# Updating the samples' recurrent states one stage later, from a second read of them

## The chip, the cores and the metric

The kernel runs on the 8 cores of one Trainium2 chip. No core waits for another: each works on half of one prompt (2048 positions and a 256-position run-up) and on 16 of the 128 samples. The time is that of the slowest core, in microseconds (us) on the device, and what is told of it is the median of several executions.

## The reference, cut to what matters

Two layers of a decoder are computed for prompts and samples, with shared weights. Layer 0 is windowed attention beside a gated mixer, layer 1 is the HGRN2 recurrence, and each is followed by a SwiGLU feed-forward. For a sample (one new token) layer 1 has a stored state of 128x128 for each of 8 heads:

```
f = lb + (1.0 - lb) * jax.nn.sigmoid(fl)
...
S = exp(log f)[..., None] * S + einsum('bhsd,bhse->bhde', 1 - f, v)    # the new state, an output
o = einsum('bhtd,bhde->bhte', q, S)                                    # what the layer goes on with
```

The output o can be had from the old state and a few small products, so the new state is needed only as an output of the kernel: for 16 samples and 8 heads, 8.4 MB in float32 per core.

## The kernel before, in words

The 18 blocks of 128 positions of a core are cut into four groups, called st0 to st3 (A, B, C and Dd in the plan). The 16 samples ride along with st2. A group goes through `l0` (layer 0's mixers), `f0` (its feed-forward), `l1` (the recurrence) and `f1` (the last feed-forward). The plan runs them in phases of two streams side by side, one group's mixers beside another's feed-forward:

```
order = [[(0, "l0", A)], [(1, "f0", A), (0, "l0", B)], [(1, "f0", B), (0, "l1", A)], [(1, "f1", A), (0, "l1", B)],
         [(1, "f1", B), (0, "l0", C)], [(1, "f0", C), (0, "l0", Dd)], [(1, "f0", Dd), (0, "l1", C)], [(1, "f1", C), (0, "l1", Dd)], [(1, "f1", Dd)]]
```

Three of these are spoken of below. **Phase 6** is `l1` of st2 with the samples, beside `f0` of st3. **Phase 7** is `l1` of st3 beside `f1` of st2. **Phase 8** is `f1` of st3 alone. In the profile of before they run from about 1075, 1310 and 1537 us.

Nobody writes the order of the instructions by hand. `P.step` names the engine (or the engines, where two could do it), the function and its arguments. A planner then sets one fixed queue per engine from a cost for each step, a due time (the phase and how far TensorE has come in it, moved by `lead`) and the buffers' lifetimes. On the chip each engine works its queue strictly in order and waits on semaphores. DMA issues stand in the queues too: weights on GpSimd (`wt<-wall`, `wt<-wsc`, L1907 and L1905), inputs and states on SyncE (`X<-sin`, L1963), outputs on ScalarE (`sts<-X`, L1291, and `y<-X`).

Buffers are tiles of pools, and an instruction that takes one waits for the end of the last user of its slot: `X` has 12 slots of 512 KB (residual blocks, and states of 8 samples), `wt` 10, `hb` 3, `bank` the 8 banks of PSUM, of which the stream of the feed-forward may hold 4.

For each head h of the samples phase 6 does this in `scan_s`. `load_state` (SyncE, twice, 8 samples each) reads the old state into an `X` tile. `old_s` (TensorE, L972) multiplies it by the queries. `vd` (L1808, on VectorE or GpSimd, whichever the planner takes) spreads the values over a diagonal, and `new_s` (TensorE, L982, four times) makes the added part of the new state from it in a bank. `decay_s` (GpSimd, L1867, four times) multiplies the tile by f. `add_state_s` (VectorE, L1678, four times) adds the bank to it. `put_state_s` (ScalarE's queue) writes it out. The rest of `scan_s` (`dot_out_s`, `vo_s`, `y_norm_s`, `y2_s`, L1685 to L1705, and `y_t_s`, L989) makes the samples' outputs.

## Time and profile before

| | |
|---|---|
| median of 3 runs | 1663.92 us (1663.13 to 1664.88) |
| the profiled execution's own time | 1668.34 us |
| its span on the slowest core (core 3) | 1666.8 us |
| spans of the 8 cores | 1660.0 to 1666.8 us |
| TensorE busy in the span | 1590.0 us (95%) |
| VectorE, ScalarE, GpSimd busy | 60%, 37%, 28% |

The span is from the first to the last instruction of a core; the execution's own time holds 1.5 us more. The profiled execution was 4.4 us over the median of the runs shown. A busy engine in the profile is one with an instruction under way; idle time is put down to what ended it.

### The profile page before, as it was taken

The numbers are of one execution on the slowest core, as the hardware profiler recorded it, in microseconds if no ns is written. First come the engines' busy times: TensorE is split into PE (matmuls) and PEld (weight loads), VectorE is DVE, ScalarE is ACT, GpSimd is POOL, SyncE is SP. The second block draws the span as 40 slices with busy tenths as digits, with TensorE's granted clock in tenths as the row PEclk, the third lists the DMA queues.
The fourth block names the chain that finished last, engine by engine and source line by source line (L and its number), as shares of the span: only waits on it lengthen the run. The fifth ranks groups of instructions, "written<-read, shape, count | busy, mean of one in ns | idle before, by whom it ended". The sixth has DMA issues, their size and how long they took to land.

```text
span 1666.8 us, 34261 instructions; the slowest of 8 cores (1660.0 to 1666.8 us)
## 1 busy us (share of the span) xinstructions
PE 1590.0 (95%) x11831; PEld 979.0 (59%) x11831; DVE 1000.4 (60%) x2123; ACT 622.1 (37%) x1162; POOL 459.6 (28%) x779
## 2 busy tenths in 40 slices
...
GB/s 195 185 96 135 128 173 181 172 121 136 187 121 179 169 143 193 172 203 236 187 198 215 153 193 159 214 143 206 179 183 214 159 143 140 126 157 203 141 161 73
DMA packets 77992, 278.07 MB, mean 167 GB/s; under 512 B 8848, under 2 KB 10544, under 8 KB 77792
## 3 DMA queue, kind: packets, MB, share of 16 engines
...
## 4 chain that ended last, share of the span: by engine, by line
PE 84%; DMA 4%; DVE 4%; issue 3%; POOL 3%; ACT 2%; SPq 0%; DVEq 0%; POOLq 0%; ACTq 0%
PE bank L672 44%; PE bank L660 28%; PE bank L899 5%; DMA wt<-wall 2%; DMA X<-xin 2%; POOL st L1818 1%; PE bank L637 1%; PE bank L738 1%; DMA X<-sin 1%; DVE hT L1312 1%; POOL wt L1907 1%; DVE p L1564 0%; PE bank L666 0%; PE bank L952 0%; PE bank L748 0%
## 5 line engine op out<-in xcount | busy, mean ns | idle before, releaser
L672 PE MATMUL bank<-hT,wt 128*128 128x320 bf16 (+3 forms) x5184 | 828.2, 316 | 8.0 <-DVE hT L1312 4.2
L672 PEld LDWEIGHTS bank<-hT,wt 128*128 128x128 bf16 x5184 | 500.4, 98 | 277.3 <-issue 22.6
L1907 POOL DMA_DIRECT2D wt<-wall x272 | 155.1, 572 | 619.3 <-PE bank L672 348.7
L660 PE MATMUL bank<-wt,af 128*128 128x512 bf16 x1452 | 324.0, 379 | 0.9 <-DVE af L1521 0.9
L1174 ACT ACTIVATE ft<-bank 128x320 f32<-128x320 f32 (+3 forms) x264 | 122.4, 465 | 396.5 <-PE bank L672 389.1
L1509 DVE SCALAR_TENSOR_TENSOR ft<-ft,bank 128x320 f32<-128x320 f32 (+3 forms) x264 | 137.4, 522 | 190.3 <-ACT ft L1174 189.7
L660 PEld LDWEIGHTS bank<-wt,af 128*128 128x128 bf16 x1452 | 140.1, 98 | 162.0 <-issue 2.1
L1503 DVE SCALAR_TENSOR_TENSOR X<-bank,X 128x512 f32<-128x512 f32 (+1 forms) x140 | 93.1, 666 | 149.6 <-PE bank L660 147.8
L1521 DVE TENSOR_TENSOR af<-ft,bank 128x320 bf16<-128x320 f32 (+3 forms) x264 | 137.6, 522 | 57.5 <-PE bank L672 38.9
L1905 POOL DMA_DIRECT2D wt<-wsc x124 | 69.7, 564 | 256.5 <-PE bank L672 163.0
L1119 ACT ACTIVATE hb<-X 128x1024 bf16<-128x1024 f32 x72 | 73.3, 1018 | 174.7 <-PE bank L637 101.0
L1818 POOL TENSOR_TENSOR st<-st,mhalf 128x1 f32<-128x1 f32 (+5 forms) x153 | 129.3, 845 | 23.7 <-POOL st L1815 1.6
L899 PE MATMUL bank<-wt,hT 128*128 128x256 bf16 x1056 | 127.3, 275 | 1.5 <-DVE hT L1312 1.5
L660 PE MATMUL bank<-wt,aTm 128*128 128x512 bf16 x528 | 123.7, 384 | 0.7 <-POOL aTm L1800 0.5
L899 PEld LDWEIGHTS bank<-wt,hT 128*128 128x128 bf16 x1056 | 102.8, 98 | 18.2 <-issue 2.5
L1815 POOL TENSOR_SCALAR st<-st 128x1 f32<-128x1 f32 (+5 forms) x153 | 36.4, 238 | 225.8 <-ACT hb L1119 98.0
L1312 DVE TENSOR_TENSOR hT<-bank,par_sb 128x1024 bf16<-128x1024 bf16 x68 | 80.8, 1218 | 15.7 <-PE bank L637 15.5
L660 PE MATMUL bank<-wt,hT 128*128 128x512 bf16 (+3 forms) x440 | 87.4, 351 | 0.6 <-DVE hT L1312 0.6
L660 PEld LDWEIGHTS bank<-wt,aTm 128*128 128x128 bf16 x528 | 51.7, 99 | 59.4 <-issue 4.3
L637 PE MATMUL bank<-identB,hb 128*128 128x128 bf16 x544 | 41.9, 232 | 37.7 <-DVE hb L1011 23.3
L1494 DVE TENSOR_TENSOR X<-bank,X 128x512 f32<-128x512 f32 (+1 forms) x70 | 46.7, 668 | 49.2 <-PE bank L660 49.1
L660 PEld LDWEIGHTS bank<-wt,hT 128*128 128x128 bf16 (+1 forms) x440 | 42.8, 101 | 33.9 <-issue 2.1
...
## 6 DMA issues: line engine op xcount, KB each, us to landing
wt<-wall POOLq DMA_DIRECT2D x252, 512.0 KB, 10.5
wt<-wsc POOLq DMA_DIRECT2D x112, 512.0 KB, 6.0
wsc<-wt SPq DMA_DIRECT2D x52, 512.0 KB, 9.8
X<-xin SPq DMA_DIRECT2D x18, 512.0 KB, 10.2
y<-X ACTq DMA_DIRECT2D x16, 512.0 KB, 9.2
X<-sin SPq DMA_DIRECT2D x16, 512.0 KB, 9.0
sts<-X ACTq DMA_DIRECT2D x16, 512.0 KB, 6.7
...
```

The costliest lines, as they stand in the source:

```text
L660: i = self.e.matmul(out, lhsT=src(k)[:, st.sl(blk)], rhs=wsel(k), start=(k == 0), stop=(k == nk - 1))
L672: i = self.e.matmul(out, lhsT=w.ap[:, w0 + k * 128:w0 + k * 128 + 128], rhs=h[:, k, lo:lo + n], start=(k == 0), stop=(k == 7))
L899: r = self.e.matmul(b.ap[:, i * 256:(i + 1) * 256], lhsT=h[:, k, st.sl(blk)], rhs=w.ap[:, k * 256:(k + 1) * 256], start=(k == 0), stop=(k ...
L1119: self.e.activation(out=hb.ap[:, 0:c], in_=x.ap[:, 0:c], func=AF.Square, scale=1.0 / 32.0, accum_out=s.ap[:, 0:1]).then_inc(*self.up("sums ...
L1174: self.e.activation(out=t.ap[:, 0:n], in_=b.ap[:, 0:n], func=AF.Tanh, scale=0.5).then_inc(*self.up("tg", st.i, l, j, ti))
L1312: self.e.tensor_tensor(out=self.K.hT[st.par][:, :, st.sl(blk)], in0=b.bf[:, 0:1024].rearrange("p (k n) -> p k n", k=8), in1=gain.unsqueeze ...
L1503: self.e.scalar_tensor_tensor(out=xs, in0=b.ap[:, 0:wd], scalar=0.5, in1=xs, op0=ALU.mult, op1=ALU.add).then_inc(*self.up("rd", l, kg, hal ...
L1509: self.e.scalar_tensor_tensor(out=t.ap[:, 0:n], in0=t.ap[:, 0:n], scalar=1.0, in1=b.ap[:, 0:n], op0=ALU.add, op1=ALU.mult).then_inc(*self. ...
L1521: self.e.tensor_tensor(out=a.ap[:, lo:lo + n], in0=t.ap[:, 0:n], in1=b.ap[:, 0:n], op=ALU.mult).then_inc(*self.up("ac", st.i, l, j, ti))
L1818: self.e.tensor_tensor(out=t.ap[0:rw, o:o + n], in0=t.ap[0:rw, i:i + n], in1=self.K.mhalf[0:rw, 0:n], op=ALU.pow).then_inc(*self.up(*done))
L1905: self.e.dma_start(out=b.ap[:, 0:cols], in_=K.wsc[K.WIDX[name]][:, 0:cols]).then_inc(*self.land(b, "w", name, si))
L1907: self.e.dma_start(out=b.ap[:, 0:cols], in_=K.wall[K.WIDX[name]][:, 0:cols]).then_inc(*self.land(b, "w", name, si))
```

## The change

For the samples the reading of the old state and its updating are parted. In phase 6 `load_state` and `old_s` stay, and the tile is free after `old_s`. What the update needs later (f, the keys' rows, the values) is kept in a new pool `sk` of 8 tiles, one per head, that lies over the tables `Tb` and `WsT`, of which layer 0 of st3 is the last user. `v_keep`, a small copy, is new. The update of a head, `update_s`, reads the state a second time (`load_state_again`) and then does the old steps `vd`, `new_s`, `decay_s`, `add_state_s` and `put_state_s`. Heads 0 to 3 are updated in phase 7, one per pair of heads of st3's recurrence, and heads 4 to 7 in phase 8. `vd` now also waits for the second read.

```diff
@@ load_state, load_state_again @@
-        b = self.take("X", ("Sin", h, q), [("ss_out", h, q)])
+        b = self.take("X", ("Sin", h, q), [("oldS", h, q)])
...
+    def load_state_again(self, h, q, gate):
+        b = self.take("X", ("Sup", h, q), [("ss_out", h, q)])
+        self.wait_clear(b)
+        self.wait_ge(*self.at(*gate))
+        self.e.dma_start(out=b.ap.rearrange("p (n e) -> p n e", n=8), in_=self.K.sin_d[h, :, 8 * q:8 * q + 8, :]).then_inc(*self.land(b, "Sup", h, q))
@@ f_s @@
+        sk = self.take("sk", ("sk", h), [(x, h, q, z) for x in ("decS", "newS") for q in range(2) for z in range(2)] + [("vd", h)])
+        self.wait_clear(sk)
+        self.wait_each([("p", x, g, kb) for x in STAGES[3].body for g in range(2) for kb in range(2)])
+        self.wait_each([("mix", x) for x in STAGES[3].body])
@@ v_keep, vd @@
+        self.e.tensor_copy(out=self.tile("sk", h).bf[:, 160:288], in_=v5[:, 4, hs]).then_inc(*self.up("vk", h))
...
-        self.wait_ge(*self.at("vce", 2, h // 2, gi))
+        self.wait_ge(*self.at("vk", h))
+        self.wait_ge(*self.at("Sup", h, 0))
@@ decay_s @@
-        self.wait_ge(*self.at("oldS", h, q))
+        self.wait_ge(*self.at("Sup", h, q))
@@ l1 @@
+            if st.i == 3:
+                update_s(p, ("f", 3, 2 * p, 0))
@@ scan_s @@
-        P.step("dve pool", VectorOrGpsimd.vd, h, vg)
+        P.step("dve pool", VectorOrGpsimd.v_keep, h, vg)
         for q in range(2):
             P.step("sp", Sync.load_state, h, q, nbytes=1 << 19, lead=0.05)
             P.step("pe", Tensor.old_s, h, q, after=[("oldS", h, 0)] if q else [("dotS", h)])
-            for z in range(2):
-                P.step("pe", Tensor.new_s, h, q, z)
-                P.step("pool", Gpsimd.decay_s, h, q, z)
-                P.step("dve", Vector.add_state_s, h, q, z)
-            put(Scalar.put_state_s, h, q, nbytes=1 << 19, given=("ss_out", h, q))
@@ update_s @@
+        P.lead = -0.1
+        for q in range(2):
+            P.step("sp", Sync.load_state_again, h, q, gate, nbytes=1 << 19, lead=0.2)
+            if q == 0:
+                P.step("dve pool", VectorOrGpsimd.vd, h)
+            for z in range(2):
+                P.step("pe", Tensor.new_s, h, q, z)
+                P.step("pool", Gpsimd.decay_s, h, q, z)
+                P.step("dve", Vector.add_state_s, h, q, z)
+            put(Scalar.put_state_s, h, q, nbytes=1 << 19, given=("ss_out", h, q))
+        P.lead = 0.0
@@ plan, after phase 8 @@
+    P.at(8, 0)
+    for h in range(4, 8):
+        update_s(h, first_pe(8, 1))
```

What this does to the queues is shown at three places. Up to the middle of the first heads of phase 6 the queues of both kernels hold the same steps in the same order.

GpSimd's queue in phase 6, before, from the first `vd` (hb<-p,mask) on. L1867 is the decay of the states, L1815 and L1818 are the steps of a reciprocal square root.

```order
L1808 TENSOR_TENSOR hb<-p,mask 128x512 x2
L1907 DMA wt<-wall 128x2048 x3
L1815 TENSOR_SCALAR st<-st 128x4
L1818 TENSOR_TENSOR st<-st,mhalf 128x4
L1905 DMA wt<-wsc 128x2048
L1867 TENSOR_TENSOR X<-X,sm 128x512 x2
L1907 DMA wt<-wall 128x2048
L1867 TENSOR_TENSOR X<-X,sm 128x512 x2
L1815 TENSOR_SCALAR st<-st 128x1
L1818 TENSOR_TENSOR st<-st,mhalf 128x1
L1867 TENSOR_TENSOR X<-X,sm 128x512 x2
```

The same place now. L1812 is `v_keep`, and `mixing` is the memory of the kept tiles.

```order
L1812 COPY mixing<-p 128x128 x2
L1919 DMA wt<-wall 128x2048 x3
L1827 TENSOR_SCALAR st<-st 128x4
L1830 TENSOR_TENSOR st<-st,mhalf 128x4
L1917 DMA wt<-wsc 128x2048
L1827 TENSOR_SCALAR st<-st 128x4
L1830 TENSOR_TENSOR st<-st,mhalf 128x4
L1919 DMA wt<-wall 128x2048
```

The decays are gone from phase 6 and two short copies stand for the two spreading steps.

VectorE's queue at the start of st3's recurrence in phase 7, before: the decays' logarithms of heads 0 and 1 are summed up (L1550 to L1570), then the keys are scaled (L1578).

```order
L1530 TENSOR_SCALAR p<-p,pp 128x512 x2
L1550 TENSOR_REDUCE sm<-p 128x4
L1556 TENSOR_TENSOR p<-p,sm 128x4
L1564 SCALAR_TENSOR_TENSOR p<-rst,p 128x256 x2
L1550 TENSOR_REDUCE sm<-p 128x4
L1570 TENSOR_TENSOR sm<-p,sm 128x4
L1556 TENSOR_TENSOR p<-p,sm 128x4
L1564 SCALAR_TENSOR_TENSOR p<-rst,p 128x256 x2
L1578 TENSOR_TENSOR p<-p 128x512
```

The same place now.

```order
L1531 TENSOR_SCALAR p<-p,pp 128x512 x2
L1555 TENSOR_REDUCE sm<-p 128x4
L1561 TENSOR_TENSOR p<-p,sm 128x4
L1569 SCALAR_TENSOR_TENSOR p<-rst,p 128x256 x2
L1555 TENSOR_REDUCE sm<-p 128x4
L1575 TENSOR_TENSOR sm<-p,sm 128x4
L1561 TENSOR_TENSOR p<-p,sm 128x4
L1820 TENSOR_TENSOR hb<-mixing,mask 128x512
L1583 TENSOR_TENSOR p<-p 128x512
```

L1820 is `vd` of head 0, with its wait for the second read of head 0's state. It stands right behind the first small steps, and the keys of head 0 are behind it.

TensorE's queue in phase 8, before: the norm's transposes (L637), then gate and up products (L672) and down products (L660) alone.

```order
L637 MATMUL bank<-identB,hb 128x128 x32
L672 MATMUL bank<-hT,wt 128x512 x184
L660 MATMUL bank<-wt,af 128x512 x88
L672 MATMUL bank<-hT,wt 128x512 x168
L660 MATMUL bank<-wt,af 128x512 x88
```

Now, its first half (the second half holds five more single `new_s`, the last of them in front of the last 88 down products):

```order
L637 MATMUL bank<-identB,hb 128x128 x32
L672 MATMUL bank<-hT,wt 128x512 x48
L982 MATMUL bank<-hb,mixing 128x512 x3
L672 MATMUL bank<-hT,wt 128x512 x32
L982 MATMUL bank<-hb,mixing 128x512
L672 MATMUL bank<-hT,wt 128x512 x32
L982 MATMUL bank<-hb,mixing 128x512
L672 MATMUL bank<-hT,wt 128x512 x32
L982 MATMUL bank<-hb,mixing 128x512
L672 MATMUL bank<-hT,wt 128x512 x32
L982 MATMUL bank<-hb,mixing 128x512 x5
L660 MATMUL bank<-wt,af 128x512 x88
```

Sixteen `new_s` (L982) have come into the phase, and the other sixteen stand in phase 7.

## Rows read from the trace of the kernel before

**Rows 1.** The page: each engine's busy time, share of the span, instructions.
```profile
PE 1590.0 (95%) x11831; PEld 979.0 (59%) x11831; DVE 1000.4 (60%) x2123; ACT 622.1 (37%) x1162; POOL 459.6 (28%) x779
```

**Rows 2.** Stretches of core 3: length, busy time per engine, granted clock, DMA share, GB/s.
```profile
1090.00:1290.00 200.00, 189.27 (x1752) 114.14 (x1750) 157.61 (x323) 77.69 (x163) 82.36 (x111) 0.98 0.85 187
1340.00:1530.00 190.00, 188.75 (x1578) 134.76 (x1576) 117.97 (x263) 82.09 (x158) 40.51 (x73) 1.00 0.52 141
1560.00:1667.00 107.00, 101.27 (x469) 45.54 (x467) 37.22 (x54) 10.75 (x18) 11.10 (x21) 0.99 0.35 122
```

**Rows 3.** Short stretches, the same columns, PE first.
```profile
1160.00:1170.00 10.00, 7.30 (x37) 2.73 (x35) 7.01 (x17) 1.17 (x5) 4.25 (x7) 0.70 0.98 231
1340.00:1350.00 10.00, 9.70 (x63) 5.90 (x61) 2.55 (x7) 5.73 (x8) 1.27 (x3) 1.00 0.06 10
```

**Rows 4.** Waits of TensorE, 1080 to 1310 us: total, times, longest.
```profile
PE bank L989 <- DVE af L1521: 2.1, 1, 2.1
PE bank L952 <- DVE p L1607: 2.1, 1, 2.1
```

**Rows 5.** Timeline around the first of them: start, length, instruction, idle before.
```profile
1123.75 2.08 POOL L1867 TENSOR_TENSOR X<-X,sm 128x512 f32<-128x512 f32 x2 [0.28 <-PE bank L972]
1123.78 1.16 DVE L1630 SCALAR_TENSOR_TENSOR Sst<-Sst,sm,p 128x128 f32<-128x128 f32 x1
1124.86 1.12 DVE L1705 SCALAR_TENSOR_TENSOR p<-p 128x128 bf16<-128x128 bf16 x1
1126.72 0.17 PE L989 MATMUL bank<-selB,p 128*128 128x16 bf16 x1 [2.15 <-DVE af L1521]
```

**Rows 6.** Timeline around the second.
```profile
1162.30 1.03 POOL L1867 TENSOR_TENSOR X<-X,sm 128x512 f32<-128x512 f32 x1
1162.42 1.46 DVE L1655 TENSOR_TENSOR p<-p,st 128x512 bf16<-128x512 f32 x1 [0.81 <-POOL st L1818]
1164.63 0.58 PE L952 MATMUL bank<-identB,p 128*128 128x128 bf16 x4 [2.13 <-DVE p L1607]
```

**Rows 7.** Groups in 1090 to 1290 us: busy, mean ns, idle before.
```profile
L1867 POOL TENSOR_TENSOR X<-X,sm 128x512 f32<-128x512 f32 x32 | 34.4, 1091 | 15.3 <-PE bank L972 15.2
L1808 POOL TENSOR_TENSOR hb<-p,mask 128x512 bf16<-128x512 bf16 x7 | 7.7, 1118 | 0.1
L1678 DVE TENSOR_TENSOR X<-X,bank 128x512 f32<-128x512 f32 x32 | 21.4, 678 | 1.7 <-POOL X L1867 1.6
L982 PE MATMUL bank<-hb,p 16*128 16x512 bf16 x32 | 6.8, 390 | 0.0
L1630 DVE SCALAR_TENSOR_TENSOR Sst<-Sst,sm,p 128x128 f32<-128x128 f32 x32 | 15.7, 491 | 1.9 <-ACT p L1010 1.0
L1607 DVE TENSOR_TENSOR p<-bank,p 128x512 f32<-128x512 f32 x8 | 5.5, 687 | 2.7 <-PE bank L918 2.7
```

**Rows 8.** Three of the same forms in 1290 to 1540 us.
```profile
L1630 DVE SCALAR_TENSOR_TENSOR Sst<-Sst,sm,p 128x128 f32<-128x128 f32 x32 | 10.9, 349 | 2.5 <-ACT p L1010 2.1
L1655 DVE TENSOR_TENSOR p<-p,st 128x512 bf16<-128x512 f32 x8 | 5.5, 693 | 2.2 <-POOL st L1818 2.1
L1607 DVE TENSOR_TENSOR p<-bank,p 128x512 f32<-128x512 f32 x8 | 5.4, 687 | 2.9 <-PE bank L918 2.9
```

**Rows 9.** The reads of the states: landing; and the DMA groups of 1090 to 1290 us.
```profile
DMA to landing us min/median/max: 5.9/9.0/17.7
...
sts<-X ACTq DMA_DIRECT2D x16, 512.0 KB, 6.7
```

**Rows 10.** Timeline at the places where `vd` of head 0 and phase 8 begin.
```profile
1340.53 3.61 PE L672 MATMUL bank<-hT,wt 128*128 128x512 bf16 x16 [0.30 <-DVE hT L1312]
1351.55 1.28 DVE L1564 TENSOR_TENSOR_SCAN p<-rst,p 128x256 f32<-128x256 bf16 x2
1537.22 1.51 PE L637 MATMUL bank<-identB,hb 128*128 128x128 bf16 x24
1544.39 11.82 PE L672 MATMUL bank<-hT,wt 128*128 128x512 bf16 x42 [1.48 <-DVE hT L1312]
```

More of the change, by code:

```diff
@@ L975, in new_s @@
     def new_s(self, h, q, z):
-        ktok, vd = self.tile("ktok", 2, h), self.tile("vd", h)
+        sk, vd = self.tile("sk", h), self.tile("vd", h)
         pr = slice(64 * q + 32 * z, 64 * q + 32 * z + NS)
@@ L981, in new_s @@
         self.wait_ge(*self.at("vd", h))
[L982 removed]
+        self.e.matmul(b.ap, lhsT=sk.bf[pr, 32:160], rhs=vd.ap[pr, 0:512], start=True, stop=True).then_inc(*self.up("newS", h, q, z))
     def y_t_s(self, h):
@@ L1055, in ktok @@
         ng = len(groups([x for x in st.body if x != SB], 4))
-        k = self.take("p12", ("ktok", st.i, h), [("kvm", st.i, h, gi) for gi in range(ng)] + [("newS", h, q, z) for q in range(2) for z in range(2) if st.samples])
+        k = self.take("p12", ("ktok", st.i, h), [("kvm", st.i, h, gi) for gi in range(ng)])
         self.wait_clear(k)
@@ L1071, in vce @@
                 ends += [("kvm", st.i, h, x) for x in range(len(groups(fb, 4)))] + [("o", st.i, h, x) for x in range(len(groups([y for y in fb if y in st.out], 4)))]
-                ends += [("vd", h), ("vo", h)] if st.samples else []
+                ends += [("vk", h), ("vo", h)] if st.samples else []
             vt = self.take("p25", ("vt", st.i, p), ends)
@@ L1288, in put_state_s @@
     def put_state_s(self, h, q):
-        si = self.tile("Sin", h, q)
+        si = self.tile("Sup", h, q)
         self.wait_each([("addS", h, q, z) for z in range(2)])
@@ L1533, in take_sm @@
         nq = [("S0", st.i, h, i) for i, b in enumerate(x for x in st.body if x != SB) if b in st.out]
-        more = [("q3", h), ("kmS", h)] + [("decS", h, q, z) for q in range(2) for z in range(2)]
+        more = [("q3", h), ("kmS", h)]
         sm = self.take("sm", ("sm", st.i, h), [("state", st.i, h, i) for i in range(nf)] + nq + (more if st.samples else []))
@@ L1539, in f_s @@
     def f_s(self, st, h, nt, nf):
-        th, pp, sm = self.tile("th", 2, h), self.K.pp, self.take_sm(st, h, nf)
+        th, pp = self.tile("th", 2, h), self.K.pp
+        sk = self.take("sk", ("sk", h), [(x, h, q, z) for x in ("decS", "newS") for q in range(2) for z in range(2)] + [("vd", h)])
+        self.wait_clear(sk)
+        self.wait_each([("p", x, g, kb) for x in STAGES[3].body for g in range(2) for kb in range(2)])
+        self.wait_each([("mix", x) for x in STAGES[3].body])
         self.wait_each([("th", 2, h, ti) for ti in range(len(tiles(0, st.width)))])
         self.wait_ge(*self.at("gains"))
-        self.e.tensor_scalar(out=sm.ap[:, 32:48], in0=th.ap[:, nt:nt + NS], scalar1=pp[:, 8 + h:9 + h], scalar2=pp[:, h:h + 1], op0=ALU.mult, op1=ALU.add).then_inc(*self.up("fS", h))
+        self.e.tensor_scalar(out=sk.ap.bitcast(F32)[:, 0:16], in0=th.ap[:, nt:nt + NS], scalar1=pp[:, 8 + h:9 + h], scalar2=pp[:, h:h + 1], op0=ALU.mult, op1=ALU.add).then_inc(*self.up("fS", h))
     def mid(self, st, h, nt, nf):
-        sm = self.tile("sm", st.i, h) if st.samples else self.take_sm(st, h, nf)
+        sm = self.take_sm(st, h, nf)
         th = self.tile("th", st.i, h)
@@ L1658, in q3_s @@
     def q3_s(self, h):
-        sm = self.tile("sm", 2, h)
+        sm, sk = self.tile("sm", 2, h), self.tile("sk", h)
         self.wait_ge(*self.at("fS", h))
@@ L1674, in add_state_s @@
     def add_state_s(self, h, q, z):
-        s = self.tile("Sin", h, q).ap.rearrange("p (n e) -> p n e", n=8)[:, 4 * z:4 * z + 4]
+        s = self.tile("Sup", h, q).ap.rearrange("p (n e) -> p n e", n=8)[:, 4 * z:4 * z + 4]
         self.wait_ge(*self.at("newS", h, q, z))
@@ L2288, in scan_s, with update_s @@
         P.step("act dve", Either.y_s, st, h)
+    def update_s(h, gate):
+        P.lead = -0.1
[9 more added lines that the diff above has]
+        P.lead = 0.0
     def setup():
```

27 lines of the change are left out of this document (16 added, 11 removed).

## The prediction

> **What bounds the kernel now.** I read the page's busy times first. TensorE has something under way for 95% of the span [rows 1], so a change pays only where TensorE stands still or runs at its lower clock, and it costs only where it makes TensorE do so. Work merely moved on another engine is worth nothing by itself. The stretches come next [rows 2]. In the stretch with the samples' states (1090 to 1290 us, phase 6) TensorE is idle for 200 - 189.27 = 10.7 us, with VectorE busy for 157.6 of 200 us (79%). In the main stretch of phase 7, with the same recurrence but no samples, it is idle for 190 - 188.75 = 1.25 us, with VectorE at 62%. In phase 8 VectorE has 37 of 107 us to do.
>
> The two longest waits of TensorE in phase 6, 2.1 us each, end with a VectorE instruction [rows 4]. The timeline says why VectorE was late. At 1123.75 us two decays of the states run on GpSimd for 2.08 us, and in that time two small VectorE instructions of 128x128 take 1.16 and 1.12 us; TensorE then waits 2.15 us for the samples' output behind them [rows 5]. At 1162.3 us a decay of 1.03 us runs, the VectorE step beside it takes 1.46 us, and TensorE waits 2.13 us [rows 6]. The groups show that this is no accident of two places. L1630 takes 491 ns on average in phase 6 and 349 ns in phase 7, while L1607, which reads a bank, takes 687 in both [rows 7, 8]. For L1630 alone that is 32 x 0.142 = 4.5 us of VectorE time; L1655, the step of 1.46 us, takes 693 ns in phase 7 [rows 8]. So it is the update's GpSimd work (32 decays and 7 spreading steps, 42.1 us, [rows 7]) that holds up VectorE.
>
> The second stall also costs clock. From 1160 to 1170 us the granted clock is 0.70 of 2.4 GHz on average [rows 3], so some 6 us of it ran at 1.2 GHz. The lost work is 10 x 0.30 = 3.0 us.
>
> **The change part by part.**
>
> 1. Out of phase 6 go 32 decays and 7 spreading steps on GpSimd, 32 adds on VectorE (21.4 us), 16 writes and 32 multiplies (6.8 us of TensorE) [rows 7]. VectorE's load falls from 157.6 by 21.4 and by at least the 4.5 us of slowing to 131.7 us, 66% of 200, near what phase 7 has. I take the floor of TensorE's idle time to be phase 7's rate (1.3 us in 200), and leave a quarter of the other 9.4 us, 2.4, to the samples' outputs, which stay and which phase 7 does not have (my choice). That gives back 10.7 - 1.3 - 2.4 = **7.0 us**. Bounds: 2.4 us (the lengthening that rows 5 and 6 show, 0.81 for L1630, 0.77 for L1655, and as much as L1630's for L1705 beside it) and 9.4 us (phase 7's rate in full).
>
> 2. The clock. If the stall at 1162 us shrinks under a microsecond the clock should not fall behind it: phase 6's average of 0.98 [rows 2] leaves room for little more than this one dip. Worth up to 3.0 us on this core, which I take: **3 us**. Lower bound 0: the dip is one of this execution, and the next kernel may have one elsewhere.
>
> 3. The moved multiplies. 32 `new_s` are 6.8 us of TensorE's time [rows 7], 0.21 us each, 16 now in phase 7 and 16 in phase 8, where TensorE has no gaps to take them. They lengthen these by 6.8 us and shorten phase 6 by 6.8 us: **0**. The cover of this is that phase 6 really becomes as dense as phase 7; without it, part of item 1 is what is lost.
>
> 4. Phase 7 takes 16 decays and one spreading step on GpSimd (17 of the 39), 16 adds and two spreading steps on VectorE. Its VectorE load rises by 16 x 0.678 + 2 x 0.68 = 12.2 us to 130 of 190 us (69%). Were TensorE's idle time in proportion to such GpSimd steps, it would be 9.4 x 17 / 39 = 4.1 us. VectorE has more slack here than phase 6 had, and the steps come one head per quarter of the phase, so I take **1.5 us**, between 0 and 4.1.
>
> 5. Phase 8 takes the other 16 decays, 16 adds and four spreading steps: 16 x 0.678 + 4 x 0.68 = 13.6 us on a VectorE that has 37 of 107 us to do [rows 2]. Its own steps read banks, like L1607, which did not slow down. **0**, at most 1.
>
> 6. Second reads. SyncE's queue holds the eight loads of phase 7 behind two cache copies and the eight of phase 8 behind the other two. The first wait for them is that of `vd`. Behind `vd` of head 0 on VectorE stand the keys of head 0, and TensorE waits for those. Its load is let go when the first 8 of the 16 multiplies that begin at 1340.53 us have ended (1342.3), and `vd`'s place is in front of the scans at 1351.55 [rows 10]: 9.2 us. The loads of before landed in 9.0 us at the median, 5.9 at best and 17.7 at worst, at a DMA share of 0.85 [rows 2, 9]; at 1340 to 1350 us the share is 0.06 [rows 3], so I take this one near the fast end. For head 4 the gate is the transpose at 1537.22, and `vd` stands behind the steps of the second gate and up pair, whose 32 multiplies end at 1544.39 + 32 x 3.61 / 16 = 1551.6 or later [rows 10]: 14 us, beside four writes of y and six more reads. Taken together **0.5 us**, between 0 and 8.5 (17.7 - 9.2). In phase 6 a tile is free after `old_s` and not after a write of 6.7 us [rows 9], so the first reads come no later than now.
>
> 7. The end. The last `new_s` stands in front of the last 88 down products, 88 x 6.8 / 32 = 18.7 us [rows 7]. Add and write behind it (0.7 and 6.7 us at the median) are over 11 us before that. **0**. The new copies `v_keep` and the wait of `f_s` for layer 0 of st3, whose last mixing is in phase 5, cost **0**: both stand where VectorE now has slack, and 8 copies of 128x128, each a quarter of L1808's size, would be at most 8 x 1.118 / 4 = 2.2 us of it [rows 7].
>
> The sum is -7.0 - 3.0 + 1.5 + 0.5 = -8.0 us, from the profiled execution's 1668.3 to 1660.3 us. That execution was 4.4 us above the median of the runs, which would put the median at 1655.9. The clock dip of item 2 is not on every core, and another core may be the slowest, so I give 1 us back: **1657 us**, 0.4% less than 1663.9.
>
> The rule that bears on items 4 and 5 is in the Trainium skill, SBUF — State Buffer, section "Who interferes with whom": a VectorE instruction with two inputs in SBUF contends with a GpSimd instruction that reads SBUF, and one with a single SBUF input outside the two-port modes does not. The trace agrees in L1630 and L1655 against L1607. By this rule phase 8 costs nothing and phase 7 takes over the collisions of its 17 steps, which speaks for 4.1 us in item 4 and would make the sum -5.4 us.
>
> **The rivals.**
>
> - *The stalls stay.* TensorE's waits of phase 6 would be those of the samples' outputs and of an order that the planner set too tight, and the GpSimd steps only sharpen them. For it: the waiting multiply of rows 5 is one of the samples' outputs. Against it: L1630 and L1705 together take 2.28 us beside that decay, and L1630 alone is 0.81 us too long. Item 1 is then 2.4 us, item 2 nothing, items 4 and 6 give back 2 to 3: 1663 to 1664.5 us.
> - *The collisions move along.* The rule above in full, with the clock dip also moving to phase 7: -7.0 + 4.1 + 0.5 = -2.4 us, 1661.5 us. It is part of the range, just inside no change.
> - *The second read comes late.* `vd` of head 0 holds up VectorE when its load takes over 9.2 us. At 17.7 us it would stand for 8.5 us with all of st3's recurrence behind it, and a stall of this length may cost clock too (3.0 us lost around 2.13 us of waiting before [rows 3, 6]). Against the 10.0 gained: +8.5 + 3.0 + 1.5, so 3.0 us slower, 1667 us; with one more such wait at a later head 1672. It decides from a landing of about 15 us on. Against it: a share of 0.06 at that time.
> - *More is won.* Phase 6 becomes as dense as phase 7 and neither phase 7 nor phase 8 pays: -9.4 - 3.0 = -12.4 us, 1651.5 us.
>
> **How the numbers follow.** 1657 and its neighbourhood of 1654 to 1660.5 get 0.52, more won 0.14, the stalls stay or move along 0.20, the late read 0.14. The range for 8 in 10 reaches from 1651.5 to 1665, so it leaves out the late read and little else. A difference under 0.2% (3.3 us) is about what can't be told from none. Faster by more (under 1660.6): 0.52 + 0.14 and a little of the third, 0.68. Within 0.2%: 0.17. Slower: 0.15.
>
> **What would show it.** In the profile of the changed kernel TensorE's idle time in the 200 us after phase 6's start should be near 4 us, and L1630's counterpart there near 350 ns, with the larger value now in phase 7. The two waits of rows 4 should be gone, and no TensorE wait over 1 us should stand near the first `vd` in phase 7 or near 1550 us. The landing of the second read of head 0 should be under 9 us. I am wrong if VectorE waits for `X<-sin`, if phase 7's idle time of TensorE grows by more than 5 us, or if phase 6 keeps its 10 us without any decay in it.

## The result, and the profile after

The changed kernel takes 1669.95 us at the median against 1664.77 us of the kernel before on the same chip. The ratio of their runs is 1.0024, with a 95% interval of 1.0016 to 1.0032: **slower by 0.24%**, where 0.4% faster was forecast. Some executions are slower, with half of the cores at a lower granted clock: the medians include them (one of 15 before, two of 15 of the change), the ratios leave them out. The profiled execution has a span of 1668.7 us on its slowest core, core 3, the same core that was read before.

The page gives TensorE 4.1 us more and GpSimd 5.7 us less than in [rows 1]; it doesn't say where the time went.

```profile
PE 1594.1 (96%) x11831; PEld 980.1 (59%) x11831; DVE 1005.4 (60%) x2136; ACT 623.2 (37%) x1158; POOL 453.9 (27%) x778
```

The stretches do. Fixed times no longer fit, since phase 7 now starts 22 us earlier, so I cut at instructions: from the last 44 small down products (L666) of phase 5 to the first of phase 7's products L899 (phase 6), from there to the last 44 of L666 (phase 7), and on to the end (phase 8). Core 3 before (columns as in [rows 2]):

```profile
1075.10:1335.57 260.47, 244.02 (x2188) 144.97 (x2187) 192.99 (x371) 101.27 (x204) 103.29 (x155) 0.97 0.79 179
1335.57:1536.50 200.93, 199.68 (x1657) 141.58 (x1658) 122.90 (x269) 83.79 (x161) 41.89 (x75) 1.00 0.54 150
1536.50:1666.80 130.30, 119.72 (x605) 54.50 (x604) 47.04 (x66) 15.43 (x25) 15.11 (x29) 0.97 0.39 133
```

The same three of the changed kernel:

```profile
1072.36:1313.24 240.88, 233.94 (x2156) 143.21 (x2156) 155.31 (x345) 98.06 (x198) 62.85 (x121) 0.99 0.72 158
1313.24:1534.34 221.10, 209.48 (x1674) 143.99 (x1678) 149.01 (x288) 88.48 (x163) 60.13 (x92) 0.98 0.63 175
1534.34:1668.70 134.36, 123.80 (x621) 54.88 (x620) 62.40 (x86) 15.43 (x25) 31.97 (x45) 0.97 0.58 191
```

Phase 6 is 19.6 us shorter, phase 7 is 20.2 us longer, phase 8 4.1 us. Idle time of TensorE is the first column less the second. In phase 6 it falls from 16.5 to 6.9 us, in phase 7 it rises from 1.25 to 11.6 us. So the gain came in full, and phase 7 took it back.

The eight cores agree in the mean. Lost clock is a stretch's length times what the granted clock lacks to 1. In phase 6 TensorE's idle time falls by 10.7 us (17.2 to 6.5) and the lost clock by 1.5 us (4.5 to 3.0); in phase 7 they rise by 10.4 us (1.6 to 12.0) and 3.2 us (0 to 3.2).

Cut so on all eight cores, with every kernel of this study (means of eight cores, us; the experiments are told below). They were measured at different times and on more than one chip, so whole times are compared by each run's ratio to the kernel before measured beside it, and not by the spans. Of e6 the last two values are not read, since the granted clock of its cores 4 to 7 was 0.98 against 0.99 on the others:

```
kernel                    phase 6   phase 7   phase 8   mean span
before                     259.3     200.9     129.8     1662.8
the change                 239.3     219.2     134.6     1664.4
e1_all8                    240.0     200.6     139.6     1654.0
e2_short_decay7            239.6     206.0     134.7     1653.5
e3_small_read              239.8     219.1     134.0     1667.9
e4_before_short_decay      251.8     200.9     129.8     1656.1
e5_fused_all8              239.6     200.6     138.7     1650.2
e6_fused_same_place        239.2     207.7     139.5     1658.2
e7_short_decay_head0       239.7     215.1     134.8     1660.1
e8_before_fused            261.7     200.9     129.7     1663.4
e9_split_decay             239.3     217.0     133.7     1661.2
e10_short_second           239.7     210.8     134.1     1655.0
```

Where phase 7 loses it, TensorE's waits from 1290 to 1530 us on core 3 say (total, times, longest). Before, the longest there was 1.0 us, for L899.

```profile
PE bank L879 <- DVE p L1583: 4.7, 3, 3.0
PE bank L952 <- DVE ft L1510: 3.1, 1, 3.1
PE bank L942 <- ACT p L1010: 2.0, 2, 1.6
```

Three of them cost clock as well. These are the stretches of 10 us in phase 7 with a granted clock under 1.00:

```profile
1330.00:1340.00 10.00, 7.00 (x47) 4.22 (x46) 8.50 (x14) 4.36 (x12) 3.60 (x4) 0.83 0.64 232
1350.00:1360.00 10.00, 6.16 (x41) 3.76 (x42) 9.67 (x20) 4.84 (x9) 4.10 (x6) 0.92 0.72 131
1360.00:1370.00 10.00, 10.00 (x82) 8.07 (x81) 7.44 (x18) 7.82 (x14) 0.53 (x1) 0.91 0.55 107
1470.00:1480.00 10.00, 8.43 (x65) 6.42 (x63) 9.35 (x18) 2.57 (x6) 4.57 (x6) 0.83 0.45 173
```

That is 10 x (0.17 + 0.08 + 0.09 + 0.17) = 5.1 us. With 10.4 us of idle time and 16 multiplies of 0.21 us (3.4 us) it makes 18.9 of the 20.2 us.

Why VectorE was late shows in the timeline of head 0's keys. The step L1583 takes 2.72 us, and two decays run beside it:

```profile
1331.59 2.72 DVE L1583 TENSOR_TENSOR p<-p 128x512 bf16<-128x512 f32 x1
1331.71 2.04 POOL L1879 TENSOR_TENSOR X<-X,mixing 128x512 f32<-128x512 f32 x2
1334.46 0.54 PE L879 MATMUL bank<-identB,p 128*128 128x128 bf16 x4 [3.00 <-DVE p L1583]
```

The same at three other places of the phase:

```profile
1383.44 0.61 POOL L1917 DMA_DIRECT2D wt<-wsc  x1
1383.58 3.11 DVE L1660 TENSOR_TENSOR p<-p,st 128x512 bf16<-128x512 f32 x1 [0.23 <-POOL st L1830]
1384.08 2.04 POOL L1879 TENSOR_TENSOR X<-X,mixing 128x512 f32<-128x512 f32 x2
...
1396.57 2.73 DVE L1583 TENSOR_TENSOR p<-p 128x512 bf16<-128x512 f32 x1
1396.70 2.04 POOL L1879 TENSOR_TENSOR X<-X,mixing 128x512 f32<-128x512 f32 x2
...
1471.14 2.65 DVE L1635 SCALAR_TENSOR_TENSOR Sst<-Sst,sm,p 128x128 f32<-128x128 f32 x1
1471.58 2.04 POOL L1879 TENSOR_TENSOR X<-X,mixing 128x512 f32<-128x512 f32 x2
```

Add start and length. L1583 and L1660 end 0.56, 0.57 and 0.56 us after the second decay has ended, L1635 0.17 us after it. Without a neighbour these steps take 0.69 and 0.35 us. So VectorE stands until both decays are through rather than running slower beside them; the two steps of the keys then have all but some 0.12 us of their work still to do. All four steps began while GpSimd was issuing a weight DMA (L1917 or L1919) directly in front of the pair, which will matter below.

Summed up, five of VectorE's groups of 1290 to 1530 us in the changed kernel:

```profile
L1635 DVE SCALAR_TENSOR_TENSOR Sst<-Sst,sm,p 128x128 f32<-128x128 f32 x32 | 15.4, 482 | 2.5 <-ACT p L1010 2.1
L1569 DVE TENSOR_TENSOR_SCAN p<-rst,p 128x256 f32<-128x256 bf16 x16 | 11.3, 750 | 0.4
L1583 DVE TENSOR_TENSOR p<-p 128x512 bf16<-128x512 f32 x8 | 9.6, 1195 | 0.3 <-ACT p L1200 0.3
L1660 DVE TENSOR_TENSOR p<-p,st 128x512 bf16<-128x512 f32 x8 | 8.7, 1085 | 2.5 <-POOL st L1830 2.4
L1612 DVE TENSOR_TENSOR p<-bank,p 128x512 f32<-128x512 f32 x8 | 5.5, 688 | 3.8 <-PE bank L918 3.8
```

And the counterparts of [rows 7] in phase 6, 1090 to 1290 us, where no decay is left:

```profile
L1635 DVE SCALAR_TENSOR_TENSOR Sst<-Sst,sm,p 128x128 f32<-128x128 f32 x32 | 11.1, 347 | 1.4 <-ACT p L1010 0.6
L1660 DVE TENSOR_TENSOR p<-p,st 128x512 bf16<-128x512 f32 x8 | 5.5, 689 | 1.4 <-POOL st L1830 1.2
```

The state step (L1630, now L1635) has changed places with itself: 491 ns in phase 6 and 349 in phase 7 before [rows 7, 8], 347 and 482 ns now.

### The profile page after: what moved, and what is told of

It is laid out like the page before. It is cut to its first block, busy times and chain, and to the rows that moved or that the text cites. A ratio compares the mean times of both kernels' runs of the same rounds, so it can differ in the third digit from the quotient of the medians.

```text
span 1668.7 us, 34255 instructions; the slowest of 8 cores (1661.2 to 1668.7 us)
## 1 busy us (share of the span) xinstructions
PE 1594.1 (96%) x11831; PEld 980.1 (59%) x11831; DVE 1005.4 (60%) x2136; ACT 623.2 (37%) x1158; POOL 453.9 (27%) x778
## 3 DMA queue, kind: packets, MB, share of 16 engines
q1 hardware_dynamic: 17152, 61.90, 11.6%
## 4 chain that ended last, share of the span: by engine, by line
PE 84%; DMA 6%; DVE 4%; issue 3%; POOL 2%; ACT 2%; SPq 0%; ACTq 0%; DVEq 0%; POOLq 0%
PE bank L672 43%; PE bank L660 27%; PE bank L899 6%; DMA X<-xin 2%; DMA wt<-wall 2%; PE bank L637 1%; DMA X<-sin 1%; POOL st L1830 1%; DMA y<-X 1%; DVE hT L1313 1%; PE bank L738 1%; DVE p L1569 1%; POOL wt L1919 1%; PE bank L972 0%; PE bank L879 0%
## 5 line engine op out<-in xcount | busy, mean ns | idle before, releaser
L672 PE MATMUL bank<-hT,wt 128*128 128x320 bf16 (+3 forms) x5184 | 831.6, 316 | 5.4 <-DVE hT L1313 4.2
L672 PEld LDWEIGHTS bank<-hT,wt 128*128 128x128 bf16 x5184 | 500.5, 98 | 275.1 <-issue 20.1
L1919 POOL DMA_DIRECT2D wt<-wall x272 | 155.1, 573 | 629.2 <-PE bank L672 369.3
L660 PE MATMUL bank<-wt,af 128*128 128x512 bf16 x1452 | 323.9, 379 | 1.2 <-DVE af L1522 1.2
L1510 DVE SCALAR_TENSOR_TENSOR ft<-ft,bank 128x320 f32<-128x320 f32 (+3 forms) x264 | 137.0, 521 | 177.8 <-ACT ft L1175 176.9
L660 PEld LDWEIGHTS bank<-wt,af 128*128 128x128 bf16 x1452 | 139.8, 98 | 162.8 <-issue 2.8
L1522 DVE TENSOR_TENSOR af<-ft,bank 128x320 bf16<-128x320 f32 (+3 forms) x264 | 137.5, 522 | 60.8 <-PE bank L672 43.3
L1917 POOL DMA_DIRECT2D wt<-wsc x124 | 70.2, 567 | 253.6 <-PE bank L672 139.1
L899 PE MATMUL bank<-wt,hT 128*128 128x256 bf16 x1056 | 127.1, 275 | 1.3 <-DVE hT L1313 1.2
L660 PE MATMUL bank<-wt,aTm 128*128 128x512 bf16 x528 | 123.7, 384 | 0.7 <-POOL aTm L1805 0.5
L899 PEld LDWEIGHTS bank<-wt,hT 128*128 128x128 bf16 x1056 | 102.7, 98 | 18.8 <-issue 2.6
L660 PE MATMUL bank<-wt,hT 128*128 128x512 bf16 (+3 forms) x440 | 87.3, 351 | 0.6 <-DVE hT L1313 0.6
L660 PEld LDWEIGHTS bank<-wt,aTm 128*128 128x128 bf16 x528 | 51.8, 99 | 59.1 <-issue 4.0
L637 PE MATMUL bank<-identB,hb 128*128 128x128 bf16 x544 | 42.5, 234 | 34.0 <-DVE hb L1011 22.6
L660 PEld LDWEIGHTS bank<-wt,hT 128*128 128x128 bf16 (+1 forms) x440 | 42.9, 101 | 33.8 <-issue 2.1
```

The costliest lines, as they stand in the source:

```text
L660: i = self.e.matmul(out, lhsT=src(k)[:, st.sl(blk)], rhs=wsel(k), start=(k == 0), stop=(k == nk - 1))
L672: i = self.e.matmul(out, lhsT=w.ap[:, w0 + k * 128:w0 + k * 128 + 128], rhs=h[:, k, lo:lo + n], start=(k == 0), stop=(k == 7))
L899: r = self.e.matmul(b.ap[:, i * 256:(i + 1) * 256], lhsT=h[:, k, st.sl(blk)], rhs=w.ap[:, k * 256:(k + 1) * 256], start=(k == 0), stop=(k ...
L1510: self.e.scalar_tensor_tensor(out=t.ap[:, 0:n], in0=t.ap[:, 0:n], scalar=1.0, in1=b.ap[:, 0:n], op0=ALU.add, op1=ALU.mult).then_inc(*self. ...
L1522: self.e.tensor_tensor(out=a.ap[:, lo:lo + n], in0=t.ap[:, 0:n], in1=b.ap[:, 0:n], op=ALU.mult).then_inc(*self.up("ac", st.i, l, j, ti))
L1917: self.e.dma_start(out=b.ap[:, 0:cols], in_=K.wsc[K.WIDX[name]][:, 0:cols]).then_inc(*self.land(b, "w", name, si))
```

## The experiments

Theory 1: the decays on GpSimd hold up the VectorE steps of st3's recurrence, and TensorE waits for those; phase 7 pays more for 16 of them than phase 6 paid for 32. Theory 2: the second reads cost it (8.4 MB more of DMA, and `vd`'s wait). Theory 3: the load moved onto VectorE and TensorE costs it, wherever the decays run.

**All heads in phase 8** (nothing of the update in phase 7):

```diff
-            if st.i == 3:
-                update_s(p, ("f", 3, 2 * p, 0))
...
-    for h in range(4, 8):
+    for h in range(8):
         update_s(h, first_pe(8, 1))
```

> The change with one difference: all eight heads are updated in phase 8, none in phase 7. Theory 1 (the GpSimd decays hold up VectorE's two-input steps, and moved beside st3's recurrence they cost TensorE there what they cost it before in phase 6): phase 8's VectorE steps read banks and do not mind, so TensorE's idle time falls to about 2 us in phase 6 and 1 to 2 us in phase 7, and 32 multiplies of 0.23 us lengthen phase 8 by 7.4 us, which phases 6 and 7 lose; about 1656 us, 8 us under before and 13 under the change. Theory 2 (the second read, 8.4 MB more on the DMA engines, is what costs): all 8.4 MB of reads and 8.4 MB of writes fall into 125 us beside the weights, so it is no faster than the change, 1669 us or more. Theory 3 (TensorE's moved multiplies have no gap to fall into): 3.7 us more in phase 8 than in the change, 1673 us.

Measured: ratio to before 0.9936 (0.9921 to 0.9951), 1658.57 us against 1669.64. Phase 7 is back at 200.6 us and phase 8 takes 139.6. So phase 6 keeps its whole gain without any update in phase 7, and half the updates cost phase 8 5 us where they cost phase 7 18.6.

**Short decays in phase 7** (1 of 128 columns, heads 0 to 3):

```diff
+        w = 1 if h < 4 and not self.B.planning else 128
-        self.e.tensor_tensor(out=s, in0=s, in1=... .broadcast_to([128, 4, 128]), op=ALU.mult)
+        self.e.tensor_tensor(out=s[:, :, 0:w], in0=s[:, :, 0:w], in1=... .broadcast_to([128, 4, w]), op=ALU.mult)
```

> The change in the same order of steps, but the decays of heads 0 to 3 (phase 7) multiply 1 of 128 columns, so that part of the update is left out. Theory 1: the waits of 3.0, 3.1 and 1.2 us of TensorE at the start of st3's recurrence go, 6 to 9 us under the change, 1661 to 1663 us. Theory 2 and theory 3: within 1 us of the change.

Measured: 0.9944 (0.9930 to 0.9958). Multiplies, adds, reads, writes and waits are all where the change has them; only the decays are short, and phase 7 goes from 219.2 to 206.0 us. The decays' length costs 13.2 us of the 18.3. Theory 1 had expected 6 to 9 us: right in direction, too low in size. Of the remaining 5.1 us the 16 multiplies are 3.4; the rest is idle time (1.2 us more than before) and lost clock (0.6 us). A wait of 2.1 us stays where the change has the one of 3.1 us behind L1510, so that one is only in part the decays'. Five of VectorE's groups in 1290 to 1530 us (core 0), and the stretch of phase 7 (core 3):

```profile
L1635 DVE SCALAR_TENSOR_TENSOR Sst<-Sst,sm,p 128x128 f32<-128x128 f32 x32 | 11.1, 348 | 2.5 <-ACT p L1010 2.1
L1569 DVE TENSOR_TENSOR_SCAN p<-rst,p 128x256 f32<-128x256 bf16 x16 | 10.2, 677 | 0.4
L1583 DVE TENSOR_TENSOR p<-p 128x512 bf16<-128x512 f32 x8 | 5.5, 690 | 0.8 <-ACT p L1200 0.8
L1612 DVE TENSOR_TENSOR p<-bank,p 128x512 f32<-128x512 f32 x8 | 5.5, 689 | 2.6 <-PE bank L918 2.6
L1660 DVE TENSOR_TENSOR p<-p,st 128x512 bf16<-128x512 f32 x8 | 5.5, 688 | 2.6 <-POOL st L1830 2.6
...
1308.44:1515.10 206.66, 204.28 (x1670) 142.87 (x1670) 132.83 (x288) 88.50 (x163) 47.44 (x92) 0.99 0.67 189
```

Against the rows of the change that is 4.3 + 1.1 + 4.1 + 3.2 = 12.7 us of VectorE time, and these four groups are not all: the copy L1011 of a state (`p<-Sst,sm`) goes from 502 to 283 ns, for one. VectorE's whole busy time in phase 7 falls from 149.0 to 132.8 us, by 16.2 us, with the same 288 steps (15.9 us in the mean of eight cores). So a decay costs VectorE 1.0 us and TensorE 13.2 / 16 = 0.83 us, and 83% of what VectorE loses reaches TensorE. L1612, which reads a bank, is the same in both.

**Small second reads** (64 KB of 512 KB each):

```diff
-        self.e.dma_start(out=b.ap..., in_=self.K.sin_d[h, :, 8 * q:8 * q + 8, :])
+        n = 8 if self.B.planning else 1
+        self.e.dma_start(out=b.ap[:, 0:128 * n]..., in_=self.K.sin_d[h, :, 8 * q:8 * q + n, :])
```

> The change in the same order of steps, but each second read brings one of its 8 samples (64 KB in place of 512), the rest of the update works on what lies in the tile. 7.3 of the 8.4 MB are left out. Theory 2: 4 us or more under the change, at 1665 us or lower. Theory 1 and 3: within 1.5 us of the change.

Measured: 1.0023 (1.0014 to 1.0033) against the change's 1.0024, phase 7 219.1 us against 219.2. Seven eighths of the extra traffic gone, nothing gained: theory 2 falls, as far as bytes go.

**The kernel before with short decays** (all 32, in phase 6; the same edit):

> The kernel before in its own order of steps, but the 32 decays of phase 6 multiply 1 of 128 columns, so most of the decay is left out; the spreading steps stay on GpSimd. Theory 1: TensorE's idle time in phase 6 falls from 10.7 us to 3 to 5 us, 5 to 8 us under before, 1657 to 1660 us. If the order set by the planner or the samples' outputs caused those waits, it stays within 2 us of before.

Measured: 0.9964 (0.9947 to 0.9981). Phase 6 is 7.5 us shorter, the other phases are unchanged. Three VectorE groups of 1090 to 1290 us, and the stretch of phase 6 (core 3):

```profile
L1630 DVE SCALAR_TENSOR_TENSOR Sst<-Sst,sm,p 128x128 f32<-128x128 f32 x32 | 11.2, 348 | 2.0 <-ACT p L1010 1.2
L1655 DVE TENSOR_TENSOR p<-p,st 128x512 bf16<-128x512 f32 x8 | 5.5, 690 | 2.9 <-POOL st L1818 2.9
L1578 DVE TENSOR_TENSOR p<-p 128x512 bf16<-128x512 f32 x8 | 5.5, 685 | 0.6 <-ACT p L1199 0.6
...
1072.67:1324.02 251.35, 240.97 (x2188) 144.63 (x2188) 181.07 (x371) 101.72 (x204) 75.65 (x155) 0.99 0.84 185
```

With full decays they take 15.7 [rows 7], 7.7 and 6.1 us: 7.3 us more. Again that is not all: VectorE's busy time in the phase is 193.0 with full decays and 181.1 us here, 11.9 us less (12.0 in the mean of eight cores). So in phase 6 a decay costs VectorE 12.0 / 32 = 0.37 us and TensorE 7.5 / 32 = 0.23 us, and 62% reaches TensorE; in phase 7 it costs VectorE 1.0 and TensorE 0.83 us. What differs is mostly how much one decay takes from VectorE (2.7 times), and for the rest how much of that reaches TensorE (1.3 times).

**All in phase 8, decay and add in one VectorE instruction per sample** (no GpSimd decay):

```diff
-                P.step("pool", Gpsimd.decay_s, h, q, z)
...
-        self.e.tensor_tensor(out=s, in0=s, in1=..., op=ALU.add)
+        for i in range(4):
+            r = self.e.scalar_tensor_tensor(out=s[:, n], in0=s[:, n], scalar=sk...[:, 8 * q + n:8 * q + n + 1],
+                                            in1=self.tile("newS", h, q, z).ap[:, 128 * i:128 * i + 128], op0=ALU.mult, op1=ALU.add)
```

> All heads updated in phase 8, and no decay on GpSimd: VectorE decays and adds in one instruction per sample (128 of them, 128x128, for which L1635's 0.348 us is the nearest price: 44.5 us in place of the adds' 21.7). Theory 1 (GpSimd's decays hold up VectorE's two-input steps): no such step is left in phase 8 but the spreading, so this wins at most the 2.4 us of waits that all-in-phase-8 still had in phase 8, 1656 to 1659 us on the scale on which that kernel had 1658.6. If VectorE's load were what counts, 23 us more of it in phase 8 would make it slower than that kernel by several us.

Measured: 0.9939 (0.9926 to 0.9952), 1655.23 us against 1665.61. Its interval and that of all heads in phase 8 overlap almost wholly; these two are the fastest complete kernels here, and both beat the kernel before and the change.

**The same instruction at the change's places:**

> The change with the heads at its places (0 to 3 in phase 7, 4 to 7 in phase 8), but VectorE decays and adds in one instruction per sample, and GpSimd does no decay. VectorE's load in phase 7 rises by 11 us over the change's. Theory 1: no collisions with decays, so 8 to 13 us under the change, 1658 to 1662 us. If VectorE's load is what held up TensorE in phase 7, it is slower than the change, over 1673 us on this scale.

Measured: 0.9969 (0.9950 to 0.9988). Phase 7 takes 207.7 us, 11.5 less than in the change, although VectorE has more work of its own in it. It is 1.7 us more than with the decays left out (206.0). Theory 3 falls for phase 7: the same decays, there, cost little on VectorE, and it is GpSimd's part that costs.

**Short decays for head 0 alone** (`h == 0`):

> The change in its own order, but only head 0's four decays in phase 7 multiply 1 of 128 columns (the rest of that decay is left out). They stand at the start of st3's recurrence, where a wait of 3.0 us follows them. If a collision costs by where it falls, this quarter wins 3 us or more of the 13 us that shortening all four heads of phase 7 won: about 1670 us where the change has 1673. If every collision costs alike, 3.3 us too; if only VectorE's total load counted, 1 us.

Measured: 0.9999 (0.9990 to 1.0008). Phase 7 is 4.1 us shorter, for four decays; the other twelve are then 13.2 - 4.1 = 9.1 us, 3.0 us a head on average. So it isn't one unlucky place at the start.

**The kernel before with the fused instruction** in phase 6:

> The kernel before, update in phase 6 as before and no second read, but VectorE decays and adds in one instruction per sample; GpSimd does no decay, VectorE has 23 us more to do in a phase where it was busy for 158 of 200 us. Theory 1: the 11 us of slowing that the decays caused go, 23 come; TensorE waits less, 3 to 6 us under before. If VectorE's load is the cause of the waits in phase 6, it is slower than before by 5 us or more.

Measured: 1.0015 (1.0006 to 1.0024), phase 6 2.4 us longer. Theory 1 expected a gain here and missed. L1630 is free of collisions, but VectorE has the fused steps in place of 21.4 us of adds [rows 7]. Two of its groups of 1090 to 1290 us on core 3, the core's phase 6 and ten us of it:

```profile
L1681 DVE SCALAR_TENSOR_TENSOR X<-X,sm,bank 128x128 f32<-128x128 f32 x128 | 35.0, 342 | 3.3 <-PE bank L972 2.9
...
L1630 DVE SCALAR_TENSOR_TENSOR Sst<-Sst,sm,p 128x128 f32<-128x128 f32 x32 | 11.1, 348 | 1.1 <-ACT p L1010 0.6
...
1072.25:1335.34 263.09, 248.05 (x2187) 147.35 (x2187) 191.30 (x465) 99.52 (x205) 66.43 (x122) 0.96 0.79 177
...
1120.00:1130.00 10.00, 9.02 (x51) 5.31 (x52) 6.01 (x21) 2.83 (x9) 0.83 (x2) 0.50 0.79 241
```

What the collisions took and what the fused steps take about cancel: VectorE is busy for 191.3 us of the phase, with 193.0 before. TensorE stands still a little less than before (15.7 against 17.2 us, mean of eight cores), but it loses more clock, 8.3 against 4.5 us, and these two make the 2.4 us. Every core has 3.4 to 10.2 us at 1.2 GHz that begin at 1117 to 1120 us, directly behind waits of `new_s` (L982) of 0.9 and 0.6 us, the first of them for a fused step; before, two of the eight cores have such a stretch there, of 3.4 us. Whether those waits are the cause no run tests. The reads are not: `old_s` (L972) waited 4.6 us for them on core 1, and 0.4 us or less on each other core.

Phase 6 gains 5.7 us more from the change than decays and multiplies explain (20.0 - 7.5 - 6.8). Most of it is idle time of TensorE, 11.4 us with short decays and 6.5 in the change. The adds left VectorE too, and so did the spreading steps on GpSimd, which the short decays leave as they were; no run parts these.

The last two runs ask why one decay costs TensorE 3.5 times as much in phase 7.

**Decays of phase 7 in pieces** (four instructions of 128x128 instead of one of 128x512; nothing is left out):

```diff
+        if h < 4 and not self.B.planning:
+            for i in range(4):
+                r = self.e.tensor_tensor(out=s[:, i:i + 1], in0=s[:, i:i + 1], in1=... .broadcast_to([128, 1, 128]), op=ALU.mult)
```

> Each of the 16 decays of phase 7 (heads 0 to 3) is written as four GpSimd instructions of 128x128, one sample each, in place of one of 128x512. The whole computation is kept. In the change a VectorE step with two SBUF inputs that met a pair of decays ended 0.55 to 0.57 us (128x512) or 0.16 us (128x128) after the end of the second one. Theory 1, VectorE is held until the GpSimd instruction beside it ends and can slip in at its end: with pieces of about 0.3 us VectorE is held for a shorter time at each meeting, L1583 falls from 1195 ns to under 950, and phase 7 takes 4 to 9 us less than in the change (219.2 us), ratio 0.998 to 1.000. Theory 2, it is held as long as GpSimd has work without a gap, or the two share the port by bytes: the same bytes and a little more GpSimd time, L1583 stays near 1195 ns or goes up, phase 7 takes as long as in the change or up to 4 us more, ratio 1.002 to 1.005.

Measured: 1.0008 (0.9997 to 1.0019), phase 7 217.0 us, 2.2 us less than in the change: between the two expectations, and L1583 with them at 1072 ns. The pieces are also longer than expected: eight take 2.9 us where a pair of whole decays took 2.04. The timeline shows both kinds of meeting. Beside the keys of one head VectorE stood through all eight pieces; a later state step was done 0.26 us before them (1469.79 against 1470.05):

```profile
1390.25 3.58 DVE L1583 TENSOR_TENSOR p<-p 128x512 bf16<-128x512 f32 x1
1390.39 2.89 POOL L1881 TENSOR_TENSOR X<-X,mixing 128x128 f32<-128x128 f32 x8
...
1467.11 2.94 POOL L1881 TENSOR_TENSOR X<-X,mixing 128x128 f32<-128x128 f32 x8
...
1467.72 2.07 DVE L1635 SCALAR_TENSOR_TENSOR Sst<-Sst,sm,p 128x128 f32<-128x128 f32 x1
```

1390.25 + 3.58 is 0.55 us after the eighth piece's end at 1393.28, as beside a pair of whole decays. So the end of a GpSimd instruction frees VectorE at some pieces and not at others: the state step got out before the eighth piece, without any gap between the pieces, and the norm's step L1660 took 732 ns on average, against 1085 in the change.

**Only the second decay of each read short** (`h < 4 and z == 1`):

> In phase 7 the second decay of each read (z = 1, 8 of the 16) multiplies 1 of 128 columns; this leaves out that part of the update. The first decays of the reads are as in the change. If VectorE's hold is the length of the whole run of decays beside it (pairs of 2.04 us become 1.05 and a short one), half of the 13.2 us that all 16 cost goes: phase 7 near 212.5 us, ratio 0.998 to 0.999. If a pair costs more than two single ones, as the holds of 2.65 to 3.11 us beside pairs against 1.46 beside a single one suggest, more than half goes: 208 to 211 us, ratio 0.996 to 0.998. If only the first decay of a pair matters, under 3 us go and phase 7 stays over 216 us.

Measured: 0.9965 (0.9951 to 0.9980). Phase 7 takes 210.8 us: 8 of the 16 decays are 8.4 of the 13.2 us. The second case of the expectation holds, two in a row cost more than two apart. The same keys now take 1.75 us, not 2.73:

```profile
1389.35 1.75 DVE L1583 TENSOR_TENSOR p<-p 128x512 bf16<-128x512 f32 x1
1389.48 1.67 POOL L1880 TENSOR_TENSOR X<-X,mixing 128x512 f32<-128x512 f32 x2
```

But eight single decays still cost 210.8 - 206.0 = 4.8 us, 0.6 us each, against 0.23 in phase 6. So runs of two explain a part of the difference and not all of it. In phase 6 too there were pairs, and in [rows 5] VectorE got in between the two.

The traces sort these cases by what stands in front of the pair. Taken are the places, on all eight cores in phases 6 and 7, where one of the steps L1564, L1578, L1630 and L1655 (or its counterpart) overlaps the first instruction of a pair of decays or spreading steps. Where the pair stood directly behind a DMA issue of GpSimd (under 0.1 us between), VectorE was held through both: 24 of 24 times before, 40 of 40 in the change. Where GpSimd had been idle first, VectorE's step was through before the pair's end, 62 of 62 and 7 of 7 times. And the change has more of the first kind: 5 of the 6 pairs in phase 7, against 6 of the 17 pairs in phase 6 before. One of the 24 is a state step of 0.35 us in phase 6 (before, core 3); in [rows 5], where GpSimd had been idle for 0.28 us, the same step got out between the two decays:

```profile
1154.89 0.53 POOL L1907 DMA_DIRECT2D wt<-wall  x1 [4.04 <-PE bank L672]
1155.43 2.04 POOL L1867 TENSOR_TENSOR X<-X,sm 128x512 f32<-128x512 f32 x2
1155.51 2.13 DVE L1630 SCALAR_TENSOR_TENSOR Sst<-Sst,sm,p 128x128 f32<-128x128 f32 x1
```

This is a sorting of places and not an experiment: no run moves the DMA issues, so it stays open whether they are the cause of the longer hold.

## Why the prediction was wrong

By phase, for core 3 (predicted, then measured): phase 6 -7.0 - 3.0 - 6.8 = -16.8, measured -19.6; phase 7 +1.5 + 3.4 = +4.9, measured +20.2; phase 8 +3.4, measured +4.1 us. The 0.5 us of item 6 belong to the last two.

- *Item 1, the stalls of phase 6*: right, and a little low. Idle time of TensorE fell by 9.5 us in the phase (7.0 taken, 9.4 as the upper bound); from 1090 to 1290 us it is 200 - 198.23 = 1.8 us where 4 was expected. The step of VectorE that collided is back at 347 ns.

```profile
1090.00:1290.00 200.00, 198.23 (x1871) 120.28 (x1870) 129.55 (x312) 80.81 (x166) 49.34 (x91) 1.00 0.76 165
```

- *Item 2, the clock*: right for phase 6. The granted clock of this stretch is 1.00 (0.98 before [rows 2]). But the dip at 1162 us was on three of the eight cores, and phase 7 got dips of its own, 5.1 us on this core, which no item held. That the clock should not fall behind a wait of under a microsecond did not hold in the run with the fused instruction in phase 6, where it fell behind waits of 0.9 us and less.
- *Item 3, the moved multiplies*: right to its size. They left phase 6 and are 3.4 us each in phases 7 and 8; with this term, idle time and clock the account of core 3 closes to 0.1 us in phase 6 (9.5 + 3.4 + 6.8 = 19.7 of 19.6; the clock's 3.4 are 3.0 from 1160 to 1170 us [rows 3] and 0.4 in the next 10) and to 1.3 us in phase 7.
- ***Item 4, the update in phase 7*, is the step that failed.** It gave 1.5 us, at most 4.1, by "9.4 x 17 / 39", as if TensorE's loss went with the number of GpSimd steps. The loss is 219.2 - 200.9 - 3.4 = 14.9 us, and 13.2 of them are the length of the 16 decays. Two assumptions were wrong. The price of one GpSimd step was taken as an average of phase 6 (9.4 / 39 = 0.24 us of TensorE). There it was about right for a decay (0.23 us, by the run with short decays), but in phase 7 a decay cost 0.83 us. [rows 5] already showed a pair of decays of 2.08 us, and what happens if VectorE doesn't get in between them was never asked, though the same trace has such places (L1630 at 1155.51 us, above). And VectorE's share of busy time (69%) was read as slack. Its busy time rose by 26.1 us (122.9 to 149.0) where 12.2 had been added up, mostly because it stood beside decays; and its steps here form a chain with TensorE, keys to transpose, state step to copy to product, so that 83% of what the decays took from VectorE reached TensorE. (Three spreading steps ran on VectorE in phase 7, not two; that is 0.7 us of it.)
- *Item 5, phase 8*: right in kind. L1522 and L1510, the gate and up steps that read a bank, take 688 and 686 ns beside 16 decays. Of the 4.8 us (eight cores) 3.4 are the multiplies. The other 1.4 us are neither idle time (10.8 us in both kernels) nor lost clock (3.9 and 3.8); they lie in TensorE's busy time, and more is not known. One VectorE step did collide, `vd`, which has two inputs in SBUF, and it stood until three decays were through, but nothing waited for it:

```profile
1563.49 3.03 POOL L1879 TENSOR_TENSOR X<-X,mixing 128x512 f32<-128x512 f32 x3
...
1563.52 3.55 DVE L1820 TENSOR_TENSOR hb<-mixing,mask 128x512 bf16<-128x512 bf16 x1
```

- *Item 6, the second reads*: right. VectorE never waited for `X<-sin`; the first reads of phase 7 were let go at 1320.17 us and head 0's first decay began at 1328.12. The late landings fell on GpSimd, where they cost nothing: its 9.5 us include one wait of 3.7 in phase 7 and one of 5.8 at the start of phase 8. The 1.7 us of L972 are a wait for a first read in phase 6, 0.5 us on this core before; in the mean of eight cores it is 0.5 us in both kernels.

```profile
  POOL X L1879: 9.5, 2
  PE bank L972: 1.7, 1
...
DMA to landing us min/median/max: 3.6/9.7/25.2
```

- *The signs*: "wrong if phase 7's idle time of TensorE grows by more than 5 us" is what happened; it grew by 10.4. And beside the first `vd` in phase 7 stands the wait of 3.0 us, where none over 1 us should have been.

Among the rivals, "the collisions move along" had the mechanism and not the price: it put 4.1 us and a dip of 3.0 into phase 7, and 14.9 us came, 13.2 of them by the decays' length. The late read, the only rival on the slower side, did not happen. The rule of the Trainium skill behind the first of these two (SBUF — State Buffer, section "Who interferes with whom") sorts these steps of VectorE as the trace does: L1635, L1583, L1660 and L1820 have two inputs in SBUF and were held, L1612, L1510 and L1522 have one and were not. The copy L1011 of a state and the step L1531, which have one tensor input, and that in SBUF, were held too (502 against 283 ns, 556 against 490); the traces don't say in which mode they run. Which of the chain's steps would collide could be read off the rule; how long a collision lasts came from the traces.
